# Output stage and experts in one block, first expert rows by one-hot products, normalisation on VectorE

## The edit

`merge_route_and_experts` replaces the two blocks by one; each engine goes from its output-stage program into its expert program (`main`, an object of class `Experts` with one method per engine). GpSimd keeps only the power for the normalisation, the scatters and the gathers; VectorE applies mean, gain, deviation and bias in two operations. A table `places` (slot numbers of the first two packs, 256 columns) is loaded when the merge is done. For each tile VectorE compares the slots with that table and adds token numbers into `token_at`; a product with ones sums them over partitions to the token numbers of packs 0 and 1. Pack 0's rows of the first eight processed tiles are gathered from DRAM; the rows of the last tile are added by a one-hot product straight from SBUF, and both arrive transposed. Pack 1 is gathered by the summed numbers. The list serves packs 2 and up. The fourth expert's weights and some small tiles lie in the space of `mergedT`, and its gate and up weights are loaded when the last tile has been routed. `stored_at` turns the order of tiles in DRAM by one.

```diff
@@ SyncE
             for j in range(W_AHEAD):
                 if j == W_AHEAD - 1:
                     sp.wait_ge(merged, 2 * len(units))
+                    sp.dma_start(places, ins["places"].to_broadcast([P, 2 * P])).then_inc(places_in, 16)
                 sp.dma_start(keep["w_gate_up"][j][:], ins["w_gate_up"][j]).then_inc(keep["w_gu_in"][j], 16)
                 sp.dma_start(keep["w_down"][j][:], ins["w_down"][j]).then_inc(keep["w_dn_in"][j], 16)
             for i, t in enumerate(tiles):
+                if i + 1 == TILES:
+                    sp.wait_ge(routed, TILES)
+                    sp.dma_start(keep["w_gate_up"][W_AHEAD][:], ins["w_gate_up"][W_AHEAD]).then_inc(keep["w_gu_in"][W_AHEAD], 16)
                 sp.wait_ge(h_ready, i + 1)
...
             sp.wait_ge(listed, 32 * TILES)
             sp.dma_start(entries, first_lists(scratch, 0)).then_inc(list_in, 16)
-            sp.wait_ge(h_out, 32 * TILES)
+            main.sync(sp)
@@ GpSimd
             for i in range(TILES):
+                if i >= 1:
+                    scatter(i - 1, 0)
                 pool.wait_ge(measured, i + 1)
                 var = mv[i % 2][:, 1:2]
                 nc.gpsimd.tensor_tensor(var, var, minus_half[:], ALU.pow).then_inc(powed, 1)
-                pool.wait_ge(powed, i + 1)
-                nc.gpsimd.tensor_scalar(minus_mean[i % 2], mv[i % 2][:, 0:1], var, -1.0, ALU.mult, ALU.mult).then_inc(minus_ready, 1)
-                t = tiles[i]
-                pool.wait_ge(normed, i + 1)
-                nc.gpsimd.tensor_tensor(h[:, t, :], h[:, t, :], ln1[:, 0, :], ALU.mult).then_inc(gained, 1)
-                pool.wait_ge(gained, i + 1)
-                nc.gpsimd.tensor_tensor(h[:, t, :], h[:, t, :], ln1[:, 1, :], ALU.add).then_inc(h_ready, 1)
...
+                if i >= 1:
+                    scatter(i - 1, 1)
+            pool.wait_ge(first_ready, 1)
+            pool.wait_ge(h_out, 32 * (TILES - 1))
+            gather_rows(pool, scratch, keep["e_rows"][0], first_tokens[0], 0, keep["rows_in"][0], TILES - 1)
+            pool.wait_ge(first_ready, 2)
+            pool.wait_ge(last_h_out, 32)
+            gather_rows(pool, scratch, keep["e_rows"][1], first_tokens[1], 0, keep["rows_in"][1])
+            for which in range(2):
+                scatter(TILES - 1, which)
             pool.wait_ge(tokens_ready, 1)
-            pool.wait_ge(h_out, 32 * TILES)
-            for e in range(2):
-                gather_rows(pool, scratch, keep["e_rows"][e], tokens, e, keep["rows_in"][e])
+            main.gpsimd(pool)
@@ TensorE
+            def assemble_first():
+                rows, t = keep["e_rows"][0], tiles[-1]
+                pe.wait_ge(only_ready, 1)
+                pe.wait_ge(added, 4 + 2 * (TILES - 1))
+                for c in range(2):
+                    nc.tensor.matmul(ps[:, c, :], zeros, ln1[:, 0, 0:512], start=True, stop=False)
+                pe.wait_ge(keep["rows_in"][0], 16)
+                for b in range(KC):
+                    nc.tensor.matmul(ps[:, b // 4, b % 4 * P:(b % 4 + 1) * P], rows[:, b * P:(b + 1) * P], only_filled,
+                                     start=False, stop=False)
+                pe.wait_ge(h_ready, TILES)
+                pe.wait_ge(own_ready, 1)
...
             turn(TILES - 1)
             route(TILES - 1)
+            sum_tokens(0)
             turn_logits(TILES - 1)
             rank(TILES - 1)
-            pe.wait_ge(slots_ready, TILES)
+            assemble_first()
+            sum_tokens(1)
             nc.tensor.matmul(ps[:, TURNED[1], 0:N_EXPERTS], ones[:], chosen[:, TILES, :], start=True, stop=True).then_inc(counted, 1)
+            main.tensor(pe)
@@ ScalarE
-                hb = h[:, tiles[t], :]
-                act.wait_ge(minus_ready, t + 1)
-                nc.scalar.activation(hb, hb, ACT.Identity, bias=minus_mean[t % 2], scale=mv[t % 2][:, 1:2]).then_inc(normed, 1)
@@ VectorE
             V = nc.vector
+            step(V.memset(over[:, 2 * D - P:2 * D + 2 * P], 0.0))
+            dve.wait_ge(places_in, 16)
...
+            def note_tokens(i, first):
+
+                t = tiles[i]
+                cols = slice(first * P, 2 * P)
+                for which in range(2):
+                    step(V.tensor_scalar(token_now[:, cols], places[:, cols], slot[:, which:which + 1], row_plus_1[:, t:t + 1],
+                                         ALU.is_equal, ALU.mult))
+                    noting = V.tensor_tensor(token_at[:, cols], token_at[:, cols], token_now[:, cols], ALU.add)
...
                 V.tensor_scalar(mean[:, 1:2], mean[:, 1:2], EPS, None, ALU.add).then_inc(measured, 1)
+                if i >= 1:
+                    note_tokens(i - 1, 0)
+                hb = h[:, tiles[i], :]
+                dve.wait_ge(h_turned, 2 * i + 2)
+                V.scalar_tensor_tensor(hb, hb, mean[:, 0:1], ln1[:, 0, :], ALU.subtract, ALU.mult).then_inc(gained, 1)
+                if i + 1 == TILES:
+                    first_of_pack(0)
+                    step(V.tensor_scalar(filled[:], ps[:, SUMMED, 0:1], 1.0, None, ALU.is_ge))
+                    V.tensor_scalar(only_filled, ident[:], filled[:], None, ALU.mult).then_inc(only_ready, 1)
                 read_logits(i)
                 pick(i)
+                dve.wait_ge(gained, i + 1)
+                V.scalar_tensor_tensor(hb, hb, mean[:, 1:2], ln1[:, 1, :], ALU.mult, ALU.add).then_inc(h_ready, 1)
             place(TILES - 1)
+            note_tokens(TILES - 1, 1)
+            first_of_pack(1)
...
+            main.vector(dve)
```

More of the change, by code:

```diff
@@ L6 @@
+import math
 from contextlib import ExitStack
@@ L1409, with merge_route_and_experts @@
 ROUTER = N_GROUPS + N_EXPERTS
-def merge_and_route(nc, ins, outs, keep, scratch):
+def merge_route_and_experts(nc, ins, outs, keep, scratch):
     with nc.cleanup_on_exit(), ExitStack() as ctx:
@@ L1431, in merge_and_route @@
         minus_half = sb("minus_half1", [P, 1])
-        mergedT = sb("mergedT", [P, KC, TOK])
+        mergedT = keep["mergedT"]
         gates = [keep["gates"][:, j * 2 * PIECE:(j + 1) * 2 * PIECE].rearrange("p (w n) -> p w n", w=2) for j in range(3)]
@@ L1440, in merge_and_route @@
         mv = [sb(f"mv{j}", [P, 2]) for j in range(2)]
+        places = over[:, 2 * D + 6 * P:2 * D + 8 * P]
+        token_at, token_now = (over[:, 2 * D + n * 2 * P:2 * D + (n + 1) * 2 * P] for n in range(2))
+        row_plus_1 = sb("row_plus_1", [P, TILES])
+        own_place, only_filled = (over[:, 2 * D + (4 + n) * P:2 * D + (5 + n) * P] for n in range(2))
+        zeros = over[:, 2 * D - P:2 * D]
+        filled = sb("filled", [P, 1])
+        first_tokens = [sb(f"first_tokens{n}", [P, 1], U32) for n in range(2)]
         empty = h[:, TILES - 1, 0:SLOTS // P].bitcast(U32)
@@ L1458, in merge_and_route @@
         most = over[:, after + TILES * (N_GROUPS + 3):after + TILES * (N_GROUPS + 3) + 1]
-        minus_mean = [over[:, after + TILES * (N_GROUPS + 4) + j:after + TILES * (N_GROUPS + 4) + j + 1] for j in range(2)]
         tokens, entries = (keep[n][:, 0:PACKS] for n in ("tokens", "entries"))
@@ L1478, in merge_and_route @@
         h_ready = sem("h_ready")
-        h_out = sem("h_out")
+        h_out, last_h_out = sem("h_out"), sem("last_h_out")
         h_turned = sem("h_turned")
@@ L1488, in merge_and_route @@
         slots_ready = sem("slots_ready")
-        minus_ready, normed, gained = sem("minus_mean_ready"), sem("h_normed"), sem("h_gained")
+        gained = sem("h_gained")
+        places_in = sem("places_in")
+        noted, tokens_summed, first_ready = sem("tokens_noted"), sem("tokens_summed"), sem("first_tokens_ready")
+        only_ready, own_ready = sem("only_filled_ready"), sem("own_place_ready")
         list_in, tokens_ready = sem("list_in"), sem("tokens_ready")
@@ L1497, in merge_and_route @@
         ones = keep["ones"]
-        N_CONST = 13
+        N_CONST = 14
         PROJECTED = ((0, 1), (3, 4))
@@ L1502, in merge_and_route, with late_sb @@
         TURN_AT, ROUTE_AT, LOGITS_AT, RANK_AT = 2, 4, 6, 12
+        SUMMED = 3
+        late = mergedT[:].rearrange("p k n -> p (k n)")[:, KC * 2 * F + F // P * D + D:]
+        taken = [0]
+        def late_sb(name, shape):
+            first, n = taken[0], math.prod(shape[1:])
+            taken[0] = first + n
+            view = late[:, first:first + n]
+            return view.rearrange("p (a b) -> p a b", b=shape[2]) if len(shape) == 3 else view
+        main = Experts(nc, ins, outs, keep, scratch, 0, W_AHEAD, "main", late_sb, ps)
         block = ctx.enter_context(nc.Block())
@@ L1518, in load_constants @@
                                  (minus_half[:], "minus_half"), (fall[:], "fall"), (lane[:], "lane"), (column[:], "column"),
-                                 (valid[:], "valid"), (away[:], "away"), (entry[:], "entry"), (earlier[:], "earlier")):
+                                 (valid[:], "valid"), (away[:], "away"), (entry[:], "entry"), (earlier[:], "earlier"),
```

(135 more changed lines are left out.)

## What the kernel has to compute

```python
def merge_and_channel_mix(...):
    merged = ga * (attn_out @ w_branch_a) + gb * (gm_out @ w_branch_b)
    h = layer_norm(DEEPNORM_ALPHA * x + merged @ w_o, ln1_g, ln1_b)
    f = hierarchical_moe(h, ...)          # best group of 4, in it the best 2 of 8 experts
    return layer_norm(DEEPNORM_ALPHA * h + f, ln2_g, ln2_b)

# an expert: (silu(h @ w_gate) * (h @ w_up)) @ w_down, widths 1024 -> 256 -> 1024
```

## Where the time went without the edit

| | |
|---|---|
| median of 3 runs | 1438.73 us (1435.58 to 1439.35) |
| profiled execution, its own time | 1435.39 us |
| span of the profiled execution | 1433.8 us |
| TensorE matmul busy | 1346.2 us (94%) |
| VectorE busy | 693.1 us (48%) |
| ScalarE, GpSimd busy | 292.6 us, 282.5 us (20% each) |
| mean granted TensorE clock | 0.976 |
| DMA rate in the expert stage, slices of the page | 404 to 413 GB/s |

### Its profile

One profiled execution on the slowest core, in us unless ns is written; L12 is line 12 of the kernel. 1 busy time (PEld: TensorE's weight loads), 2 busy tenths in 40 slices (PEclk: granted clock), 3 DMA queues, 4 the chain that ended last, 5 costly groups with the idle time before them and its releaser, 6 DMA issues. The chain is left out here.

```text
span 1433.8 us, 19143 instructions
## 1 busy us (share of the span) xinstructions
PE 1346.2 (94%) x6667; PEld 688.7 (48%) x6667; DVE 693.1 (48%) x1635; ACT 292.6 (20%) x633; POOL 282.5 (20%) x319
## 2 busy tenths in 40 slices
PE   8999999899999999999899989999964999999995
PEld 2444444344456666666577656544432333333321
DVE  0211122388898888996265943555561111111126
ACT  0100122222231111111356420011110111111115
POOL 3122000023330000010134400144441111111113
PEclk9999999999999999999999999999986999999998
DMA  9311002220022111110132329911116899999936
GB/s 320 93 56 53 16 16 75 75 64 0 0 96 76 67 67 67 66 66 31 40 91 67 126 77 340 385 34 30 30 30 216 333 404 409 405 413 411 409 140 277
DMA packets 70028, 213.99 MB, mean 149 GB/s; under 512 B 15900, under 2 KB 41628, under 8 KB 59579
## 3 DMA queue, kind: packets, MB, share of 16 engines
q1 hardware_dynamic: 55978, 184.61, 34.4%
q0 software_dynamic: 12688, 27.76, 5.7%
q10 hardware_dynamic: 1280, 0.53, 0.2%
HBM read 186.34 MB, written 34.65 MB: 154 GB/s over the span
## 5 line engine op out<-in xcount | busy, mean ns | idle before, releaser
L257 PE MATMUL ps_mixer<-front,x_all 128*128 128x512 f32 (+1 forms) x448 | 182.1, 562 | 1.7 <-ACT wi L402 1.7
L947 DVE TENSOR_SCALAR_CACHE_REDUCE front<-score,bound 128x384 bf16<-128x384 f32 (+2 forms) x198 | 174.0, 940 | 0.4 <-DVE bound L969 0.3
L1980 PE MATMUL main_ps_experts<-w_gate_up,w_o 128*32 128x512 f32 (+1 forms) x1024 | 171.0, 599 | 1.6 <-DVE w_o L2069 1.6
L257 PEld LDWEIGHTS ps_mixer<-front,x_all 128*128 128x128 f32 x448 | 83.8, 191 | 92.8 <-issue 82.3
L1620 PE MATMUL ps_merge<-w_o,mergedT 128*128 128x512 f32 x256 | 117.7, 602 | 0.0
L775 PE MATMUL ps_mixer<-x_all,front 128*128 128x344 f32 x384 | 114.4, 453 | 0.0
L775 PE MATMUL ps_mixer<-x_all,w_gate 128*128 128x344 f32 x384 | 113.3, 453 | 0.0
L1980 PE MATMUL main_ps_experts<-w_a,w_o 128*64 128x512 f32 (+1 forms) x256 | 113.1, 594 | 0.0
L2074 DVE TENSOR_TENSOR w_o<-w_o,main_ps_experts 128x256 f32<-128x256 f32 x24 | 10.1, 421 | 173.1 <-ACT w_o L2035 173.1
L775 PEld LDWEIGHTS ps_mixer<-x_all,w_gate 128*128 128x128 f32 x384 | 72.7, 190 | 37.5
L775 PEld LDWEIGHTS ps_mixer<-x_all,front 128*128 128x128 f32 x384 | 72.6, 190 | 37.1
(11 more groups left out here) (317 smaller groups left out, 1838.7 us busy)
## 6 DMA issues: line engine op xcount, KB each, us to landing
w_gate_up<-in_w_gate_up SPq DMA_DIRECT2D x24, 2048.0 KB, 14.9
w_down<-in_w_down SPq DMA_DIRECT2D x24, 1024.0 KB, 12.7
w_a<-in_w_gate_up SPq DMA_DIRECT2D x8, 2048.0 KB, 11.0
gates<-in_w_down SPq DMA_DIRECT2D x8, 1024.0 KB, 6.5
front<-in_w_qkvi SPq DMA_DIRECT2D x7, 930.0 KB, 15.8
w_gate_up<-pair_out SPq DMA_DIRECT2D x6, 1024.0 KB, 9.9
w_gate<-in_w_gate SPq DMA_DIRECT2D x4, 1280.0 KB, 6.3
front<-in_w_gate SPq DMA_DIRECT2D x4, 1280.0 KB, 5.9
```

Source lines behind the costliest of these rows:

```text
L257: mm = nc.tensor.matmul(ps[:, g % 2, 0:c1 - c0], x_all[:, k, t * P:(t + 1) * P], w[:, k, c0:c1], start=(k == 0), stop=(k == KC - 1))
L947: V.tensor_scalar(waste[0:n, at - width:at], s, column(bound, g), None, compare, ALU.add, accum_out=column(number, g)).then_inc(taken, 1)
L1980: mm = nc.tensor.matmul(ps[c0:c1, GU, :], rowsT[j][:, k, c0:c1], w_gu[b][:, k, :], start=(k == 0), stop=(k == KC - 1))
```

## On the chip

Run time stayed within half a per cent, up by 0.45%.

Over 11 runs the changed kernel took 1443.28 us (1439.84 to 1448.95); the kernel before took 1436.57 us in 11 runs (1434.24 to 1439.67; the 1438.73 us further up is the median of its first three). The ratio is 1.0045, 95% interval 1.0033 to 1.0057: slower by 6.7 us. The profiled execution of after has a span of 1441.0 us, against 1433.8 us.

A forecast was written before the change was run, and what follows sets the result against it. The prediction took TensorE to set the end wherever it is fed. From 1438.7 us, less 8.2 in the passage to the experts, plus 10.9 at the output stage's start, it summed to 1441.4; predicted 1441 us, range 1430 to 1449.

The forecast's parts named there:

- a change within 0.3%: Whole kernel: time within 0.3% of the kernel before, chance 0.38; faster by over 0.3% had 0.27, slower 0.35.
- Both mechanisms: Output-stage start: VectorE awaits the places table, loss 10.9 us; passage to experts: block end and gathers leave it, gain 8.2 us.
- The loss at the start: Start of output stage: VectorE awaits the places table, landing near 924, before its first addition; TensorE stands longer; loss 10.9 us.
- The way that the prediction gave for a faster kernel: Output-stage start: small table lands among the large loads, costs 2 us instead of 10.9, time 1432.5 us; no separate chance.
- Lower clock: Output-stage start: after TensorE's longer wait, perhaps 1 us more at a lower clock.
- Normalisation on VectorE and the noting of token numbers: Tiles of the output stage: adds about 4 us of VectorE work to a period in which it has room.
- The gain in the passage: After the last projection: block end and both gathers leave the path, expert products start at 1087 instead of 1095.27; gain 8.2 us.
- Slots: Passage to experts: without GpSimd's elementwise work VectorE's stretched operations shrink, slots come about 2.8 us sooner, near 1073.1.
- The sum that numbers the second pack: Passage to experts: TensorE makes it at about 1075.7; the second gather follows it, ahead of the last scatters.
- VectorE's wait for the list: Passage to experts: VectorE awaits the list (1083.8) before expert code, then copies half the first rows until 1086.8; products at 1087.

## Afterwards

### Why the prediction was right, and where its terms were off

The main cause of the slower time is the wait for the table of slot numbers. VectorE waits for it ahead of the first addition, though nothing reads it until a tile later, and it lies in the queue behind 6 MB of expert weights: 128 KB took 16.5 us to land, and TensorE went from 0.37 to 13.09 us of idle time at its first transposes. With the table and its wait alone added to the kernel before, the time rose by 13.7 us, from 1436.45 in runs beside it to 1450.16; with the whole change but the wait moved to the table's first use it was 1426.44 us. So the change is an improvement of about 10 us, turned into a loss by one early wait. Most of that improvement is the normalisation on VectorE, which alone brought the kernel before to 1429.1 us (1426.26 to 1435.21); everything else in the change took 2.7 us more off, with ranges of runs that overlap (1425.39 to 1432.2 with the wait moved).

Point by point:

- The prediction said 1441 us, 2.7 us above the 1438.73 that it started from, out of a gain of 8.2 us in the passage from the last tile to the first expert products and a loss of 10.9 us at the start of the output stage; it gave a change within 0.3% the largest chance. It was 1443.28 us, 6.7 us (0.45%) above 1436.57. Both mechanisms it named were the right ones, but that the time came within 2.3 us is in part luck: the loss was 3.2 us larger, the gain in the passage 1.2 us smaller, a gain of 4.1 us in the tiles was not foreseen, some 4.1 us in places that it did not name went the other way, and the median that it started from, of three runs, stood 2.2 us above that of eleven.
- The loss at the start was put at 10.9 us: the table was to land near 924, TensorE to stand 9.9 us longer, and 1 us to go to a lower clock. The table landed at 928.04, 16.4 us after the start of the projection of the few tokens where 13.6 was taken (924 less 910.38): the landing was worked out from that of the load behind it, which took 21.1 us where 18.7 was used. The way that the prediction gave for a faster kernel, a table that lands among the large loads at a cost of 2 us, did not occur. The stretch from that projection to the first transposes grew by 12.7 us (18.64 against 5.92). Lower clock: the changed kernel's stretches of 10 us (busy us of TensorE, weight loads, VectorE, ScalarE, GpSimd, then the granted clock, DMA share, GB/s) read

```profile
915.00:925.00 10.00, 2.23 (x8) 0.68 (x4) 0.00 (x0) 0.00 (x0) 0.00 (x0) 0.76 1.00 422
925.00:935.00 10.00, 4.68 (x14) 2.88 (x15) 5.57 (x9) 1.17 (x2) 1.44 (x1) 0.56 0.86 348
935.00:945.00 10.00, 10.00 (x39) 5.42 (x38) 5.40 (x21) 0.26 (x1) 0.00 (x0) 1.00 0.00 0
```

  The granted clock was full up to 915 and fell during the wait, towards the lower of its two levels (1.2 of 2.4 GHz), and was full again from 935; the kernel before shows 1.00 in all three stretches. The first transposes took 1.97 us instead of 1.38, and the four projection products behind them 2.77 instead of 1.88. From the first tile's transposes to the last tile's it took 140.06 us, and 138.62 us with the wait moved: 1.4 us for the clock. Together 14.1 us, not 10.9.
- Normalisation on VectorE and the noting of token numbers were said to add about 4 us per tile, in a period that has room for them, and no term of the sum was given to the tiles. It fits, but the step missed a gain. Without GpSimd's two elementwise operations per tile, VectorE's logits operation takes 256 ns instead of 1387, TensorE gets the choice of experts in time, and a tile's period falls from 17.84 to 17.50 us. Put alone into the kernel before, VectorE's normalisation took 4.1 us off the eight tiles, 3.5 us off the passage, and brought the kernel to 1429.1 us. The Trainium skill ("SBUF — State Buffer", section "Who interferes with whom") says that a VectorE instruction with two SBUF inputs contends with a GpSimd instruction that reads SBUF; the trace agrees, 1387 against 256 ns for such an operation, and 251 ns both times for one with an input in PSUM; one stretched operation of the kernel before ended at 1051.33, 0.06 us behind GpSimd's. The prediction used this effect for the last tile only.
- The gain in the passage was put at 8.2 us and was 7.0 (29.33 against 36.30 us from the last tile's first transposes to the first expert products). Normalisation on VectorE alone gave 3.5 us of it, so the first rows' new way to the experts gave about half. Slots came 2.6 us sooner, as said (2.8). The sum that numbers the second pack was to be made 16.7 us after the last tile's first transposes and came 17.8 us after them. The numbers that it adds up were ready at 1085.97, and it ran at 1088.14. In front of it in TensorE's order stand four products with zeros (from 1081.18, 3.38 us), 16 products of the first pack's gathered rows (from 1084.47) and 16 one-hot products, about 2 us for each sixteen. The gather, issued at 1076.52, took 7.9 us and landed as the products with zeros ended. That the fourth expert's 2 MB, issued at 1074.80, slowed this gather (that of the second pack took 4.7 us) is argued, not tried; nor was a sum ahead of those products.
- That VectorE's wait for the list would hold the first products was right: with the list read behind VectorE's first copy, the passage fell from 29.33 to 20.62 us. The median fell by 5.5 us only, to 1437.79: in the profiled execution 0.7 us of the gain was lost again to the third pack's gather, and six of the ten runs, at a lower mean granted clock, lay 5 to 9 us above the profiled one.
- Not foreseen: the first 64 expert products took 9.45 us instead of 8.38. They ran at a lower granted clock (0.72 from 1099 to 1109 us, where the kernel before shows 0.85 from 1095 to 1105). With the table alone and with the normalisation alone, which leave this code as before, they took 9.04 and 9.01 us, so part of this is variation. And the stretch from the last pack's products to the end took 66.30 instead of 64.60 us. It was 66.53 us with the wait moved and 65.32 with the list read later, against 64.97 and 64.99 with one part of the change alone. Some 1.4 us of it lie behind the issue of the last store: from there to the end of the span it is 7.5 to 7.7 us in the three kernels that keep the output stage and the experts as two blocks and 8.9 to 9.1 us in the three that join them; the cause stays open.

In the spans of the profiled executions the sum is +12.7 (first transposes) - 2.6 (eight tiles: normalisation less clock) - 7.0 (passage) + 1.1 (first two packs) + 1.7 (end) + 1.3 (ahead of what the change touches, variation) = +7.2 us of span; the medians differ by 6.7 us.

### What to carry to other kernels

Put a wait where the data is first read, not where its consumer's program begins: an engine stops in order, and what it would have done first may be what the bottleneck needs next. A small table costs its place in the queue, not its size, so give it time, as the moved wait did here, or perhaps issue it ahead of the large loads (not tried here). When elementwise work moves from GpSimd to VectorE, read the small operations that ran beside it too: they may have been stretched, and on the bottleneck's path.

### What the runs showed of the hardware

The table cost the queue more than its bytes. The 2 MB load issued at the end of the merge landed after 18.7 and 19.5 us in the two kernels without the table, and after 21.1, 21.7, 21.0 and 20.7 us in the four that have the table just ahead of it: some 2 us for 128 KB, which at the expert stage's 410 GB/s would be 0.3 us by estimate. The table is one row of 1 KB read once for each of 128 partitions; whether it is that form that costs was not tried.
